# Two-block transformer on one core: the order of twelve matmuls in a weight unit, by row half first instead of by column half first

**Profiler page.** One profiled execution on the slowest core, in us unless ns is written; L12 is line 12 of the kernel. 1 busy time (PEld: TensorE's weight loads), 2 busy tenths in 40 slices (PEclk: granted clock), 3 DMA queues, 4 the chain that ended last, 5 costly groups with the idle time before them and its releaser, 6 DMA issues.

```text
span 3350.9 us, 33676 instructions
## 1 busy us (share of the span) xinstructions
PE 2879.0 (86%) x12943; PEld 2328.3 (69%) x12943; DVE 1935.3 (58%) x2304; ACT 1241.8 (37%) x1505; POOL 49.6 (1%) x85
## 2 busy tenths in 40 slices
PE   1499996447697999999997999876898999999986
PEld 0388885337475778888875888765676887888774
DVE  7678666765357555555566444464545546556454
ACT  0234444231034444344443443432444444443432
POOL 2000000000000000000000000000000000000000
PEclk9799998779598999999998999657999999999998
DMA  9577883120165555555574554203444555555542
GB/s 354 194 265 275 288 278 111 38 88 7 69 217 190 187 185 178 185 185 179 187 247 155 188 188 140 83 0 126 141 149 155 180 188 181 174 189 171 176 154 76
DMA packets 146239, 563.00 MB, mean 168 GB/s; under 512 B 13816, under 2 KB 18023, under 8 KB 137808
## 3 DMA queue, kind: packets, MB, share of 16 engines
q1 hardware_dynamic: 141568, 538.28, 46.9%
q0 software_dynamic: 4560, 23.20, 1.9%
HBM read 556.99 MB, written 4.46 MB: 168 GB/s over the span
## 4 chain that ended last, share of the span: by engine, by line
PE 75%; DVE 14%; ACT 4%; issue 4%; DMA 2%; POOL 1%; DVEq 0%; ACTq 0%; POOLq 0%
PE banks L364 22%; PE banks L366 21%; PE banks L365 21%; DMA raw_weights<-in_w_ada 2%; ACT weights_high L312 2%; PE banks L422 1%; DVE weights_low L324 1%; DVE lhs_low L435 1%; DVE mod_in L344 1%; PE banks L963 1%; DVE modulation L1929 1%; DVE x_rows L407 1%; DVE y_rows L1275 1%; PE banks L958 1%; PE banks L994 1%
## 5 line engine op out<-in xcount | busy, mean ns | idle before, releaser
L324 DVE TENSOR_TENSOR weights_low<-raw_weights,weights_high 128x1024 fp32r<-128x1024 f32 (+4 forms) x894 | 1025.1, 1153 | 1037.9 <-ACT weights_high L312 1036.6
L312 ACT ACTIVATE weights_high<-raw_weights 128x1024 fp32r<-128x1024 f32 (+4 forms) x894 | 891.8, 1002 | 1292.8 <-PE banks L366 1238.8
L364 PE MATMUL banks<-weights_high,lhs_high 128*128 128x512 f32 (+3 forms) x2560 | 1015.8, 397 | 27.9 <-DVE lhs_low L435 15.2
L365 PE MATMUL banks<-weights_low,lhs_high 128*128 128x512 f32 (+3 forms) x2560 | 1006.3, 393 | 0.0
L366 PE MATMUL banks<-weights_high,lhs_low 128*128 128x512 f32 (+3 forms) x2560 | 1006.1, 393 | 0.0
L364 PEld LDWEIGHTS banks<-weights_high,lhs_high 128*128 128x128 f32 x2560 | 488.8, 191 | 141.8 <-DVE lhs_low L435 17.3
L366 PEld LDWEIGHTS banks<-weights_high,lhs_low 128*128 128x128 f32 x2560 | 489.1, 191 | 110.9
L365 PEld LDWEIGHTS banks<-weights_low,lhs_high 128*128 128x128 f32 x2560 | 489.3, 191 | 106.5
L364 PE MATMUL banks<-weights_high,hid_high 128*128 128x512 f32 x856 | 341.3, 399 | 18.5 <-DVE hid_low L1906 9.7
L365 PE MATMUL banks<-weights_low,hid_high 128*128 128x512 f32 x856 | 339.7, 397 | 0.0
L366 PE MATMUL banks<-weights_high,hid_low 128*128 128x512 f32 x856 | 339.5, 397 | 0.0
(11 more groups left out here) (379 smaller groups left out, 1969.5 us busy)
## 6 DMA issues: line engine op xcount, KB each, us to landing
raw_weights<-in_w_ff SPq DMA_DIRECT2D x128, 1024.0 KB, 5.0
raw_weights<-in_w_in SPq DMA_DIRECT2D x112, 1024.0 KB, 5.2
raw_weights<-in_w_ada SPq DMA_DIRECT2D x96, 1024.0 KB, 5.1
raw_weights<-in_w_up SPq DMA_DIRECT2D x80, 1024.0 KB, 4.9
raw_weights<-in_w_down SPq DMA_DIRECT2D x42, 1024.0 KB, 5.1
raw_weights<-in_w_out SPq DMA_DIRECT2D x32, 1024.0 KB, 5.1
raw_weights<-in_w_ckv SPq DMA_DIRECT2D x8, 1024.0 KB, 4.9
raw_weights<-in_w_up SPq DMA_DIRECT2D x16, 384.0 KB, 3.2
```

The costliest lines, as they stand in the source:

```text
L312: act.activation(WHI[:, u % SPN, 0:c.width], RAW[:, n % RAWN, k % 2, 0:c.width], ACT.Copy).then_inc(S("high_made"), 1)
L324: dve.tensor_tensor(WLO[:, u % SPN, 0:c.width], RAW[:, n % RAWN, k % 2, 0:c.width], WHI[:, u % SPN, 0:c.width].bitcast(F32), ALU.subtract) ...
L364: nc.tensor.matmul(o, lh[:, k, tk], hi, start=(k == 0), stop=False)
L365: nc.tensor.matmul(o, lh[:, k, tk], lo, start=False, stop=False)
```

**Starting point.**

| what | before |
|---|---|
| device time, median of three (lowest to highest) | 3354.54 us (3353.82 to 3354.89) |
| span of the profiled execution | 3350.9 us |
| TensorE matmul busy | 2879.0 us, 86% of the span |
| TensorE weight load busy (overlaps the matmuls) | 2328.3 us, 69% |
| VectorE busy | 1935.3 us, 58% |
| ScalarE busy | 1241.8 us, 37% |
| mean granted TensorE clock | 0.920 of full speed |
| L364, L365, L366 on the chain that ended last | 22%, 21%, 21% |

**Task.**

```python
def first_block(x, c, w_ada, ...):
    mod = silu(c) @ w_ada + b_ada
    sh_m, sc_m, gt_m, sh_f, sc_f, gt_f = split(mod, 6)
    h = rmsnorm(x, pre_mix_norm) * (1 + sc_m) + sh_m
    proj = h @ w_in                                   # 2048 x 8208
    y = concat(hgrn2_group(proj), gdn_group(proj)) @ w_out   # 2048 x 2048
    x = x + gt_m * rmsnorm(y, post_mix_norm)
    h = rmsnorm(x, pre_ffn_norm) * (1 + sc_f) + sh_f
    y = square(relu(h @ w_ff1)) @ w_ff2               # 2048 x 8192, 8192 x 2048
    return x + gt_f * rmsnorm(y, post_ffn_norm)

def second_block(x, mem, ...):
    x = x + hybrid_mixer(rms_norm(x))                 # w_in 2048 x 6168, w_out 2048 x 2048
    x = x + memory_cross_attention(rms_norm(x), rms_norm(mem))
    x = x + conv_ffn(rms_norm(x))                     # w_up 2048 x 11008, w_down 5504 x 2048
    return rms_norm(x)
```

**Change tried.** The loops over column half and row half change places, and the three products become the middle loop. For one row half, the two column halves follow each other for each of the three products, with the same stationary tile; bank t and bank 2 + t are written in turn. The number of matmuls and weight loads, their sizes, the signals and the number of waits stay. Before a row half's first product, TensorE now waits for both of its banks. In the last unit of a chunk the banks end in the order 0, 2, 1, 3, after products 5, 6, 11 and 12; before, it was 0, 1, 2, 3 after products 3, 6, 9 and 12. The functions that empty the banks aren't touched.

```diff
-                for h, w in halves:
-                    hi, lo = WHI[:, s, 512 * h:512 * h + w], WLO[:, s, 512 * h:512 * h + w]
-                    for t in range(TT):
-                        b = 2 * h + t
-                        if k == 0 and c.at["done"][b] > 0:
-                            pe.wait_ge(S(f"bank_free{b}"), val(c.at["done"][b], c.ddone[b], i))
-                        tk = slice(128 * t, 128 * t + 128)
-                        o = PS[:, b, 0:w]
-                        nc.tensor.matmul(o, lh[:, k, tk], hi, start=(k == 0), stop=False)
-                        nc.tensor.matmul(o, lh[:, k, tk], lo, start=False, stop=False)
-                        mm = nc.tensor.matmul(o, ll[:, k, tk], hi, start=False, stop=(k == c.kn - 1))
-                        if b == c.banks - 1:
-                            mm.then_inc(S("unit_used"), 1)
-                        elif k == c.kn - 1:
-                            mm.then_inc(S(f"bank_done{b}"), 1)
+                for t in range(TT):
+                    tk = slice(128 * t, 128 * t + 128)
+                    if k == 0:
+                        for h, w in halves:
+                            if c.at["done"][2 * h + t] > 0:
+                                pe.wait_ge(S(f"bank_free{2 * h + t}"), val(c.at["done"][2 * h + t], c.ddone[2 * h + t], i))
+                    for turn, (rows, part) in enumerate(((lh, WHI), (lh, WLO), (ll, WHI))):
+                        for h, w in halves:
+                            b = 2 * h + t
+                            mm = nc.tensor.matmul(PS[:, b, 0:w], rows[:, k, tk], part[:, s, 512 * h:512 * h + w],
+                                                  start=(k == 0 and turn == 0), stop=(k == c.kn - 1 and turn == 2))
+                            if turn < 2:
+                                continue
+                            if b == c.banks - 1:
+                                mm.then_inc(S("unit_used"), 1)
+                            elif k == c.kn - 1:
+                                mm.then_inc(S(f"bank_done{b}"), 1)
```

**Effect.** Change in run time: +2.2%.

The changed kernel takes 3425.56 us (median of five, 3424.38 to 3434.87) against 3354.89 us: 70.7 us more, a ratio of 1.0217 with a 95% interval of 1.0205 to 1.023. The profiled execution's span grew from 3350.9 to 3423.2 us, by 72.3 us; the mean granted clock is 0.921 against 0.920 before.

A forecast was written before the change was run, and what follows sets the result against it. The prediction took TensorE to bound the kernel where the change acts. It added 58 boundaries x 1.15 us = 67 us, less some 5 us, to the old time, giving 3416 us, between 3396 and 3432.

The forecast's parts named there:

- Writing banks in turn: Inside a chunk, matmuls alternating between two banks keep their pace of one every 0.233 us, so nothing is saved.
- the strongest way to the other side: Bank alternation hides about 0.02 us per step, saving some 205 us over 10,248 matmuls, about 3216 us; chance of faster 0.03.
- the 5 us that the forecast took off: Some 5 us given back at chunk boundaries where transposes or other work already stand between the chunks.
- At a boundary emptied by VectorE: TensorE starts the next chunk after VectorE's third addition instead of its first, 1.2 us later.
- At a boundary emptied by ScalarE: Bank 1 ends about 0.23 us before the unit's end; two evacuations must follow before bank 2: 1.1 to 1.2 us.
- the two evacuations: At a ScalarE boundary, evacuations of 0.59 us each, two needed after bank 1 ends before bank 2 is free.
- drain and restart: At a ScalarE boundary, about 0.2 us added for a matmul's drain and for restarting.
- The sum: Over the whole kernel, 58 chunk boundaries x 1.15 us = 67 us lost, less some 5 us.
- the 58: Chunk boundaries with four banks on both sides and no norm between: 7 first input projection, 23 and 20 feed-forward, 8 elsewhere.

**Why the prediction was right.**

**The main cause.** A chunk is a run of up to 1024 output columns that collect in PSUM banks 0 to 3; at a chunk boundary VectorE or ScalarE empties the old chunk's banks while TensorE begins the next chunk. The kernel became 70.7 us slower mainly because TensorE, at the start of a chunk, now needs banks 0 and 2 together, while the engines that empty the last chunk's banks still hand them over as 0, 1, 2, 3. With the first unit of each chunk put back into the old order, and the other units left in the new one, the kernel took 3359.26 us against 3353.96 us before: the loss fell from 70.7 to 5.3 us. In the full change 63.8 us were lost at these boundaries.

**Writing banks in turn was said to save nothing. Right.** The old trace already had matmuls that stayed in a bank and matmuls that changed it, all 0.233 us apart; after the change two products start 0.47 us apart, the same pace. With the new order in all units but the first of each chunk, the kernel didn't go below the time of before (3359.26 us against 3353.96). The saving of some 205 us, named as the strongest way to the other side, did not come. That figure was also a little high: only 9,768 of the 10,248 products counted lie in chunks with two column halves, which makes 195 us, and 3216 us leaves out the 5 us that the forecast took off; by the prediction's own terms it was about 3221 us.

**At a boundary emptied by VectorE, 1.2 us were expected: two more additions at 0.60 us. Right.** The 25 such boundaries lost 31.0 us, 1.20 us each at the median (1.29 us at the 12 inside the first feed-forward network's loop). With only the waits moved and all products in the old order they lost the same 31.0 us, and with the changed kernel's banks emptied in the order 0, 2, 1, 3 they lost 16.1 us, 0.60 us each at the median. So this half is the early claim times the additions that stand before it.

**At a boundary emptied by ScalarE, 1.1 to 1.2 us were expected, for another reason: bank 1 ends with the eleventh product, and two evacuations follow. Right.** The 30 boundaries lost 32.8 us, 1.19 us each at the median, and ScalarE's timeline shows the chain: one evacuation, 0.80 us idle until bank 1 ends, then the rest. It needs both the late bank 1 and the early claim: with the claim alone these boundaries lost 5.3 us, with the late end alone 0.1 us (and 1 us behind them, in the first units). The parts of the sum were less exact than the sum: at the boundary followed in the trace the two evacuations took 1.09 us, not 1.18, because ScalarE starts them 0.49 us apart, and drain and restart took 0.34 us, not 0.2 (ScalarE resumed 0.20 us after the eleventh product's step had ended, and TensorE 0.14 us after bank 2 was free). That these two errors nearly cancel is luck.

**The sum: 58 boundaries at 1.15 us, less some 5 us for boundaries with other work between the chunks, or 62 us. Right at the boundaries, short elsewhere.** The boundaries lost 63.8 us. At three of the 58 nothing was lost: in both networks TensorE waited there for other data and already took 3.2, 4.9 and 11.4 us from the last start to the next. Three in the second network lost only 0.5 us, because TensorE paused there before as well (0.93 us from start to start), and one lost 0.8 us, because four transposes filled part of the wait. That is about what the 5 us stood for. Most boundaries with four transposes in between gave nothing back, though: the transposes already lay inside the old step of 0.60 us, and the longer wait came after them. What the forecast lacked is the 7.6 us outside the boundaries: 2.1 us are TensorE's slower start after the new pauses where ScalarE empties, and some 2.8 us are products that ran at another granted clock than before. So 3416 us was forecast and 3425.56 us measured, within the range of 3396 to 3432.

**What stays open.** About 3 of the 7.6 us, and whether the change itself moved the clock. With the waits moved alone and no product moved, 10.4 us lay outside the boundaries, about 6 of them by the clock.

**What to carry to other kernels.**

When a matmul loop is reordered, compare three orders at the seam between two accumulations: in which order the banks end, in which they are emptied, and in which the next accumulation first needs them. A steady state that keeps its pace says nothing about the seam; here 55 seams of about 1.2 us were 63.8 of the 70.7 us lost. Keeping the old order in the first unit of each chunk took nearly all of it away (3359.26 us), though the new order then gained nothing over the kernel before. In the trace of before the seam was almost invisible (8.4 us of waits), because the orders agreed.

The Trainium skill's page "Perfetto Trace Analysis" says in "Optimizing Tensor Performance", under "Matmuls", that independent matmul groups should rotate through different PSUM banks so that ScalarE's and VectorE's evacuation of one overlaps the next group's matmuls. This case's traces agree: with the rotation 0, 1, 2, 3 four evacuations by ScalarE, 2.38 us in all, ran under the matmuls without a pause, and with the banks written and claimed in pairs, but still emptied as 0, 1, 2, 3, the evacuations held TensorE up by 1.2 us at a seam.

**What the runs showed of the hardware.**

At a granted clock of 1.00 (2.4 GHz) a matmul of 512 fp32r columns with its own weight load started every 0.233 us, in both kernels and in all three variants: whether or not the bank or the stationary tile changed from one matmul to the next made no difference. At the lower level (1.2 GHz) the step was 0.427 us. A stationary tile used twice in a row was loaded twice (12,943 loads for 12,943 matmuls), at a median of 0.188 us a load, hidden under the matmuls.

The Trainium skill's page "TensorE: Matmul & The Clock Gate" gives, in "Back-to-back issue gap", 216 ns as the warm gap at 512 columns for isolated matmuls and about 131 ns for a sustained stream of load and matmul pairs. Neither is seen here: in the stretch from 1400 to 1500 us of the kernel before, where the granted clock was 1.00, the step was 0.233 us, and the measurement decides.

After a wait the first product's successor started late: 0.34 us after it (1173.64 to 1173.98 in the trace of before) instead of 0.233 us. In these traces a pause so cost 0.07 to 0.1 us beyond itself (the step behind it was 0.31 to 0.34 us); with pairs of products, the step from the first pair to the second after the pause was 0.54 us (1190.71 to 1191.25) instead of 0.47 us.
